# Gate biases in one stacked pass, and an earlier split of the last expert's slabs

**Profiler page.** How to read it: one execution, slowest core, us unless ns; L and a number is a source line. 1 busy time by engine, 2 the same in 40 slices (tenths; PEclk the granted TensorE clock), 3 DMA queues, 4 the chain that set the end, 5 groups by cost and what they waited for, 6 DMA issues and landing times.

```text
span 1565.7 us, 17367 instructions
## 1 busy us (share of the span) xinstructions
PE 1520.9 (97%) x6858; PEld 1001.6 (64%) x6859; DVE 1194.4 (76%) x1059; ACT 1001.3 (64%) x774; POOL 191.8 (12%) x79
## 2 busy tenths in 40 slices
PE   7999999997899999999999999999999999999995
PEld 3444456555566776777777777776777777777763
DVE  4154356525798998888888888888888888888883
ACT  4123233113677777777777777777777777777773
POOL 0000000000121111111112211111111112111110
PEclk9999999995999999999999999999999999999998
DMA  6221111316799999999999999999999999999982
GB/s 227 90 86 54 54 54 54 118 41 228 273 392 361 375 374 367 378 372 372 371 373 369 363 381 358 381 369 379 370 370 369 375 377 363 374 353 382 376 305 75
DMA packets 91973, 458.20 MB, mean 293 GB/s; under 512 B 8752, under 2 KB 8880, under 8 KB 59056
## 3 DMA queue, kind: packets, MB, share of 16 engines
q1 hardware_dynamic: 82480, 428.24, 70.9%
q0 software_dynamic: 7168, 25.17, 7.3%
q10 hardware_dynamic: 2240, 3.64, 0.6%
HBM read 439.85 MB, written 19.27 MB: 293 GB/s over the span
## 4 chain that ended last, share of the span: by engine, by line
PE 92%; DVE 3%; ACT 1%; DMA 1%; issue 1%; POOL 0%; POOLq 0%; DVEq 0%; ACTq 0%
PE ps L1342 15%; PE ps L1347 15%; PE ps L1344 14%; PE ps L1148 12%; PE ps L1356 8%; PE ps L1361 7%; PE ps L1358 7%; PE ps L1262 4%; PE ps L1329 1%; PE ps L1370 1%; PE ps L1335 1%; PE ps L1322 1%; PE ps L1174 1%; DVE w_lo L989 1%; DMA HT<-h_rows,place_idx 1%
## 5 line engine op out<-in xcount | busy, mean ns | idle before, releaser
L989 DVE TENSOR_TENSOR w_lo<-ring,w_hi 128x2048 fp32r<-128x2048 f32 x384 | 869.7, 2285 | 129.0 <-PE ps L1347 82.2
L585 ACT ACTIVATE w_hi<-ring 128x2048 fp32r<-128x2048 f32 x384 | 731.7, 1915 | 208.7 <-PE ps L1347 182.0
L1342 PE MATMUL ps<-w_hi,ht_hi 128*96 128x512 f32 x1024 | 283.9, 399 | 4.0 <-issue 4.0
L1347 PE MATMUL ps<-w_lo,ht_hi 128*96 128x512 f32 x1024 | 278.2, 393 | 2.3 <-DVE w_lo L989 2.3
L1344 PE MATMUL ps<-w_hi,ht_lo 128*96 128x512 f32 x1024 | 277.8, 393 | 0.0
L1347 PEld LDWEIGHTS ps<-w_lo,ht_hi 128*96 128x96 f32 x1024 | 165.5, 162 | 73.9 <-DVE w_lo L989 3.2
L1344 PEld LDWEIGHTS ps<-w_hi,ht_lo 128*96 128x96 f32 x1024 | 165.6, 162 | 71.0
L1342 PEld LDWEIGHTS ps<-w_hi,ht_hi 128*96 128x96 f32 x1024 | 158.3, 162 | 63.8 <-issue 6.2
L419 POOL DMA_INDIRECT sums<-HT,place_row x32 | 64.4, 2011 | 935.0 <-ACT HT L621 901.9
L1148 PE MATMUL ps<-ring,HT 128*128 128x512 f32 x320 | 141.6, 600 | 0.3 <-ACT arena L471 0.3
L412 POOL DMA_INDIRECT HT<-h_rows,place_idx x32 | 124.3, 3883 | 123.4 <-DVE place_row L963 114.5
(11 more groups left out here) (221 smaller groups left out, 1055.8 us busy)
## 6 DMA issues: line engine op xcount, KB each, us to landing
ring<-in_w SPq DMA_DIRECT2D x384, 1024.0 KB, 7.6
ring<-in_w_in SPq DMA_DIRECT2D x6, 2048.0 KB, 7.8
ring<-in_w_out SPq DMA_DIRECT2D x2, 2048.0 KB, 7.9
X<-in_x SPq DMA_DIRECT2D x4, 512.0 KB, 6.2
ring<-in_w_in SPq DMA_DIRECT2D x4, 512.0 KB, 9.4
h_rows<-HT ACTq DMA_DIRECT2D x4, 512.0 KB, 2.6
sums<-X SPq DMA_DIRECT2D x4, 512.0 KB, 8.2
out<-sums SPq DMA_DIRECT2D x4, 512.0 KB, 5.5
```

Source lines behind the costliest of these rows:

```text
L585: nc.scalar.activation(w_hi[g % HIGHS][:, :], slot_of(g), ACT.Copy).then_inc(whi_ready, 1)
L989: TT(w_lo[g % LOWS][:, :], slot_of(g), w_hi[g % HIGHS][:, :].bitcast(f32), ALU.subtract).then_inc(wlo_ready, 1)
L1342: MM(ps[0:CAP, c, :], a_hi, hi[:, c * W:(c + 1) * W], start=k == 0, stop=False)
L1347: m = MM(ps[0:CAP, c, :], a_hi, lo[:, c * W:(c + 1) * W], start=False, stop=False)
```

**Old kernel.**

- median of 3 runs: 1569.85 us (1567.88 to 1571.28)
- the profiled execution: its time, its span: 1567.44 us, 1565.7 us
- TensorE (PE) busy: 1520.9 us, 97%
- VectorE (DVE) busy: 1194.4 us, 76%
- ScalarE (ACT) busy: 1001.3 us, 64%
- DMA, mean: 293 GB/s
- chain that ended last, by engine: PE 92%, DVE 3%, ACT 1%, DMA 1%

**Task.**

```python
logits = ht @ w_router + b_router
top_val, top_idx = lax.top_k(logits, 4)
gates = softmax(top_val)
# for each token and each of its four experts e
u   = h @ w1[e] + b1[e]
act = glu(u) * (lin(u) + 1)            # clamped SwiGLU
out += gate * (act @ w2[e] + b2[e])
```

**Modification.**

`b2` is loaded three times into 96 rows, earlier, and rounded to high parts; in the last 32 rows the low parts take their place. The gates are transposed three times side by side onto 96 rows and rounded to high parts; in the middle 32 rows their low parts take their place. One product over the 96 rows then gives high x high + low x high + high x low in one pass. All eight stand ahead of slab 0; the last two reuse banks 0 and 1. VectorE adds products 6 and 7 before the first slab split, and 4 and 5 after it. Apart from that, on ScalarE the high parts of slabs 380 and 381 come before that of the last activation, and on VectorE the low part of slab 380 comes before its low part. A few new semaphores are left out of the diff.

```diff
@@ -44,7 +44,7 @@
 SLOT_OF = [0, 1, 6, 7, 10, 11, 8, 9, 2, 3, 4, 5]
 HIGHS, LOWS = 4, 3
 PLACES = 4
-BIAS_BANK = [0, 1, 2, 3, 4, 5, 4, 5]
+BIAS_BANK = [0, 1, 2, 3, 4, 5, 0, 1]
 DIST = 896
@@ -208,7 +208,7 @@
         chose = cut(12288, TOPK * NB * NE, TOPK, NB * NE)
         gated = cut(12800, TOPK * NB * NE, TOPK, NB * NE)
         logits = cut(13312, NB * NE, NB, NE)
-        gts = cut(13568, NB * NE, NB, NE)
+        gts = cut(13568, NB * 3 * NE, NB, 3, NE)
         b1_sb = arena[:, 14336:14336 + W]
         over_key = cut(14336, (MAX_CHUNK - 1) * NE, MAX_CHUNK - 1, NE)
         posm = cut(14848, MAX_CHUNK * NE * NB, MAX_CHUNK, NE, NB)
@@ -220,8 +220,8 @@
         onehot = HT[:, 2 * D:2 * D + NB * CAP].rearrange("p (b c) -> p b c", b=NB)
         b1_hi, b1_lo = over("b1_hi", "HT", 2432, W), over("b1_lo", "HT", 2944, W)
         sel = over("sel", "HT", 3456, CAP)
-        gatesT = HT[0:NE, 3552:3552 + T]
-        b2_sb = HT[0:NE, D:2 * D]
+        gates_st, b2_st = over("gates_st", "HT", 3552, T), over("b2_st", "act_hi", 0, D)
+        b2_sb = arena[0:3 * NE, 8704:8704 + D]
 
         ps = ctx.enter_context(nc.psum_tensor("ps", [P, 8, W], f32))
...
@@ -361,7 +362,7 @@
                     if g == RING:
 
                         for b in range(NB):
-                            sp.wait_ge(bias_added, 2 * (b + 1))
+                            sp.wait_ge(bias_added, 2 * NB)
                             sp.dma_start(sums[b * P:(b + 1) * P, :], X[:, b, :]).then_inc(sums_begun, 16)
                         sp.dma_start(sums[T:T + CAP, :], X[0:CAP, 0, :]).then_inc(sums_begun, 16)
                     if g >= RING:
@@ -555,6 +556,9 @@
 
             act.dma_start(b1_sb, b1r).then_inc(b1_in, 16)
             act.dma_start(wr_sb, w_router.rearrange("a (k p) e -> p (a k) e", p=P)).then_inc(wr_in, 16)
+            act.wait_ge(mixT_done, 2 * NB)
+            for i in range(3):
+                act.dma_start(b2_sb[i * NE:(i + 1) * NE], b2.rearrange("a e d -> (a e) d")).then_inc(b2_in, 16)
 
             def h2T_out(b):
                 act.wait_ge(h2T_done, b + 1)
@@ -573,9 +577,11 @@
                     h2T_out(b - 1)
                 act.wait_ge(h2_ready, b + 1)
                 act.dma_start(h2_v[b], h2[:, b, :]).then_inc(h2_stored, 16)
+                if b == 1:
+                    act.wait_ge(b2_in, 48)
+                    nc.scalar.activation(b2_st[0:3 * NE, :], b2_sb, ACT.Copy).then_inc(b2hi_ready, 1)
             h2T_out(NB - 1)
             act.wait_ge(h2_stored, 16 * NB)
-            act.dma_start(b2_sb, b2.rearrange("a e d -> (a e) d")).then_inc(b2_in, 16)
 
             def w_high(g, s):
@@ -628,7 +634,7 @@
             act.wait_ge(lg_done, NB)
             w_high(2, 2)
             act.wait_ge(gT_done, 1)
-            nc.scalar.activation(gatesT[0:NE], ps[0:NE, 2, :], ACT.Copy).then_inc(gT_ready, 1)
+            nc.scalar.activation(gates_st[0:3 * NE, :], ps[0:3 * NE, 2, :], ACT.Copy).then_inc(gT_ready, 1)
             act.wait_ge(b1_in, 16)
             nc.scalar.activation(b1_hi[:, :], b1_sb, ACT.Copy).then_inc(b1hi_ready, 1)
             act.wait_ge(eye_ready, 1)
@@ -653,8 +659,9 @@
                         gate(p - 1)
                     if p == NE - 1 and s == 11:
                         gate(NE - 1)
+                    if p == NE and s == 1:
                         act_high(NE - 1, ht_hi[:, NE % 2, :])
-                    if 2 <= p < NE and s == 3 or p == NE and s == 0:
+                    if 2 <= p < NE and s == 3 or p == NE and s == 2:
                         act.wait_ge(slab_used, last_down(p - 2))
                         y_out(p - 2, (p - 2) % PLACES)
                     if p == 1 and s == 8 or 2 <= p < NE and s == 6:
@@ -914,6 +921,9 @@
                     TT(cell, bank(w if w < 4 else w % 2), cell, ALU.add).then_inc(res_ready, 1)
                 norm_x(b, NB + b)
                 h2_out(b)
+            v.wait_ge(b2hi_ready, 1)
+            TT(b2_st[2 * NE:3 * NE, :], b2_sb[2 * NE:3 * NE, :], b2_st[2 * NE:3 * NE, :].bitcast(f32), ALU.subtract
+               ).then_inc(b2lo_ready, 1)
             choose(0)
             choose(1)
             choose(2)
@@ -976,10 +986,12 @@
             places(0, 0)
             link(ins)
             link(TT(pairs, gated[:, 0:2, :], gated[:, 2:4, :], ALU.add))
-            TT(gts.rearrange("p b e -> p (b e)"), gated[:, 0, :], gated[:, 1, :], ALU.add).then_inc(gts_ready, 1)
+            one, two = (gated[:, k, :].rearrange("p (b e) -> p b e", b=NB).unsqueeze(2).to_broadcast([P, NB, 3, NE])
+                        for k in range(2))
+            TT(gts, one, two, ALU.add).then_inc(gts_ready, 1)
             v.wait_ge(gts_ready, 1)
             v.wait_ge(consts, 7)
-            nc.vector.tensor_copy(tokens[:, :, :, 2], gts.rearrange("p b e -> p e b")).then_inc(table_ready, 1)
+            nc.vector.tensor_copy(tokens[:, :, :, 2], gts[:, :, 0, :].rearrange("p b e -> p e b")).then_inc(table_ready, 1)
 
             def w_low(g):
@@ -1046,12 +1058,15 @@
 
             v.wait_ge(gate_done, 1)
             place_gates(0).then_inc(gate_read, 1)
-            for w in range(4):
+            v.wait_ge(gT_ready, 1)
+            TT(gates_st[NE:2 * NE, :], ps[NE:2 * NE, 2, :], gates_st[NE:2 * NE, :].bitcast(f32), ALU.subtract
+               ).then_inc(gTlo_ready, 1)
+            for w in (0, 1, 2, 3, 6, 7):
                 gate_bias(w)
             w_low(0)
             rows_low(0, 0)
-            gate_bias(4)
-            gate_bias(5)
+            for w in (4, 5):
+                gate_bias(w)
             v.wait_ge(b1hi_ready, 1)
             TT(b1_lo[:, :], b1_sb, b1_hi[:, :].bitcast(f32), ALU.subtract).then_inc(b1lo_ready, 1)
             w_low(1)
@@ -1065,8 +1080,6 @@
                     g = first_slab(p) + s
                     if g >= 2:
                         w_low(g)
-                    if p == 0 and s in (2, 3):
-                        gate_bias(4 + s)
                     if p + 1 < NE and s == 2:
                         if p:
                             v.wait_ge(hrT_done, p + 1)
@@ -1086,6 +1099,7 @@
                         act_low(p - 1, act_hi[:, :], act_lo[:, :])
                     if p == NE - 1 and s == 11:
                         act_row(NE - 1)
+                    if p == NE and s == 0:
                         act_low(NE - 1, ht_hi[:, NE % 2, :], ht_lo[:, NE % 2, :])
                     if p == 2 and s == 4:
                         for c in range(1, MAX_CHUNK):
@@ -1378,8 +1392,8 @@
 
             def gate_bias(w):
 
-                MM(bank(BIAS_BANK[w]), gatesT[:, w // 2 * P:(w // 2 + 1) * P], b2_sb[:, w % 2 * W:(w % 2 + 1) * W],
-                   start=True, stop=True).then_inc(bias_done, 1)
+                MM(bank(BIAS_BANK[w]), gates_st[0:3 * NE, w // 2 * P:(w // 2 + 1) * P],
+                   b2_st[0:3 * NE, w % 2 * W:(w % 2 + 1) * W], start=True, stop=True).then_inc(bias_done, 1)
 
             pe.wait_ge(consts, 7)
             pe.wait_ge(hot_ready, 1)
@@ -1388,20 +1402,22 @@
             m.then_inc(idx_done, 1)
             pe.wait_ge(gts_ready, 1)
             for b in range(NB):
-                m = TR(ps[0:NE, 2, b * P:(b + 1) * P], gts[:, b, :], ident[:, :])
+                m = TR(ps[0:3 * NE, 2, b * P:(b + 1) * P], gts[:, b, :, :].rearrange("p r e -> p (r e)"), ident[:, :])
             m.then_inc(gT_done, 1)
             pe.wait_ge(table_ready, 1)
             pe.wait_ge(idx_ready, 1)
             for b in range(NB):
                 m = MM(ps[0:CAP, 6, 2:3], onehot[:, b, :], tokens[:, 0, b, 2:3], start=b == 0, stop=b == NB - 1)
             m.then_inc(gate_done, 1)
-            pe.wait_ge(gT_ready, 1)
-            pe.wait_ge(b2_in, 16)
-            for w in range(6):
+            pe.wait_ge(gTlo_ready, 1)
+            pe.wait_ge(b2lo_ready, 1)
+            for w in range(2 * NB):
+                if w >= 6:
+                    pe.wait_ge(bias_added, w - 5)
                 gate_bias(w)
             pe.wait_ge(gate_read, 1)
             turn_rows(0)
-            pe.wait_ge(bias_added, 4)
+            pe.wait_ge(bias_added, 6)
 
             for p in range(NE + 1):
                 for s in range(slabs_of(p)):
@@ -1430,9 +1446,6 @@
                         up_bias(p)
                     if s == 0 and p + 1 < NE:
                         index(p + 1, p + 1)
-                    if p == 0 and s in (2, 3):
-                        pe.wait_ge(bias_added, 3 + s)
-                        gate_bias(4 + s)
                     if p == 1 and s == 5 or 2 <= p < NE and s == 2:
                         if p + 1 < NE:
                             pe.wait_ge(gates_read, p + 1)
```

More of the change, by code:

```diff
@@ L262, in build_layer @@
             "gts_ready", "gT_done", "gT_ready", "bias_done", "bias_added"))
-        n2_in, b1hi_ready, b1lo_ready, eye_ready, gate_done, gate_read, gates_read = (sem(n) for n in (
-            "n2_in", "b1hi_ready", "b1lo_ready", "eye_ready", "gate_done", "gate_read", "gates_read"))
```

(3 more changed lines are left out.)

**Forecast.** TensorE at 1.2 GHz was taken to end every wait at the router's handover and to pace later slabs. 4.5 + 5 + 1.3, about 11 us of 1569.85, gave 1559.0 us, 8 in 10 within 1554.5 to 1563.5.

**Effect.** The edit saved 0.57% of the run time.

| | before | changed |
|---|---|---|
| median of 6 runs each | 1568.51 us (1567.63 to 1571.28) | 1559.15 us (1557.8 to 1563.71) |
| ratio, 95% interval | | 0.9943 (0.9933 to 0.9953) |
| profiled execution: time, span | 1567.44, 1565.7 us | 1558.97, 1557.3 us |
| PE busy | 1520.9 us | 1513.0 us |
| DVE, ACT busy | 1194.4, 1001.3 us | 1196.8, 1002.4 us |

The median before was 1569.85 us over its first three runs and 1568.51 us over six; the difference of 9.36 us uses the latter.

The account below looks back on a forecast made before the run.

Parts of the forecast that it names:

- The half-clock price: Gate-bias products ahead of slab 0: one pass each at 1.2 GHz costs 0.43 us, eight in 3.4 us.
- two-pass products: Ahead of slab 0 in the kernel before: six gate-bias products, two passes each, take 10.53 us.
- Slab 0 comes 4.5 us earlier: Router's handover to the experts: cheaper gate-bias products, less VectorE's work, let slab 0 start near 380 us, 4.5 us earlier.
- the later start: Gate-bias products start 1.6 us later: VectorE subtracts low parts (gates 0.7 us, bias 0.4 us showing) and writes a wider table.
- Five us more among the slabs: From slab 0's start, without the two products and their adds among the slabs: 16 us in place of 21.1.
- The end gives 1.3 us: Slabs 380 onward: ScalarE's split waits behind the activation's, leaving gaps before three low parts; 1.3 us won.
- The gain is kept to the end: Slabs after the head: TensorE paces them, so the time gained earlier is kept to the end.
- the earlier store of the sums does no harm: Transfer of the gate-bias sums: leaves some 20 us earlier, claimed to do no harm.
- a clock that stays low, or rises early: After 372 us: half clock through five or more further slabs, near 1573 us (slower 0.03); earlier rise gives up to 2.5 us.

**Why the prediction was right, and which terms were off.**

The forecast was 1559.0 us; the median was 1559.15 us. Its sum was 11 us from a start of 1569.85 us, and the measured gain is 9.4 us from 1568.51 us: the closeness of the time is luck, as the gain was over-estimated by 1.5 us and the starting time by 1.3 us.

**The main cause.** The gate biases leave the slab stream, and one stacked pass makes them cheap enough to stand ahead of it. Eight float32 products ahead of slab 0 took 13.94 us at the half clock; stacked, the same eight took 3.78 us. With the products moved ahead but left in float32, the kernel took 1571.53 us against 1568.92 us (four of its ten runs took 1567.58 to 1569.16 us, the others 1571.41 us or more); stacked but with two of them left among the slabs, 1562.76 us; stacked and all moved ahead, 1559.98 us against the same 1568.92 us, and with the new order at the end 1559.15 us against 1568.51 us. So the stacking alone carries about two thirds of the gain (6.2 of 8.9 us), and the move pays only with it.

**The half-clock price** (0.43 us a product, eight in 3.4 us). Right: they start 0.43 us apart, but for the first two. The eight took 3.78 us in the chain of waits, 0.4 us more than forecast. The Trainium skill, "TensorE: Matmul & The Clock Gate", section "Wait — 56ns, not 53.3ns?", gives 426.7 ns for a product of 512 columns on the cold array; the trace agrees, with 1.71 us for four. The Trainium skill, "FP8 and Floating Point Precision", section "TensorE Precision Notes", says that true float32 takes four passes. The trace agrees in cost: it shows two instructions for each product, but 13.94 / 8 = 1.74 us a product, four times 0.43 us. To call them two-pass products, as the forecast did, counts instructions.

**Slab 0 comes 4.5 us earlier.** Mis-sized: 3.8 us. The way from the first gate product to slab 0 shrank from 14.01 to 7.85 us, 6.2 us, and 6.1 us were forecast (4.5 + 1.6). What was mis-sized is the later start: the forecast let the gate products start 1.6 us later; they started 2.37 us later. The low part of the bias held the router's third set of products back by 0.6 us, not 0.4 us: before, they followed on the turn of the last rows at once, and now their chain of waits goes through that subtraction and the first choice. The router's products then took 6.53 us, not 6.14 us; this part is scatter as much as effect, for the kernel with the float32 products moved ahead, which has the old router, took 6.88 us for them, and the three stacked kernels 6.53 to 7.01 us. Behind them the table three times as wide took 0.3 us more, and the subtraction of the gates' low parts with the waits around it 1.0 us, not 0.7 us.

**Five us more among the slabs.** Right: from slab 0's start to the start of slab 4's last part it went from 21.1 to 16.4 us, and 16 us was forecast; to that part's end it is 4.9 us less (22.25 to 17.35 us). With all eight products ahead of slab 0 in float32 the stretch fell by 4.8 us, with the products stacked and two left among the slabs by 1.2 us: what held slabs 3 and 4 was VectorE's add and split behind each bias product, and hardly the product.

**The end gives 1.3 us.** Mis-sized: 0.94 us. The forecast read the price off the gaps before TensorE's weight loads (0.62 us for one of three), and these are more than its products lose. Loads overlap products: in the kernel before, slabs 380 to 382 start 3.23 and 3.10 us apart (1537.41, 1540.64, 1543.74 us) and 2.78 us apart after the change, so the 0.62 us gap cost 0.45 us and the next 0.32 us, and slab 380's own start 0.18 us. With the stacked products ahead of slab 0 and only the order at the end put back, the stretch from the last activation's turn to the last product was 15.66 us again, in place of 14.73 us.

**The gain is kept to the end, and the earlier store of the sums does no harm.** The first holds from expert 3 on: TensorE is 8.61 us earlier there and at expert 31 (counted, as all such shifts here, from the last product of the input projection). The second missed a cost: the gather of expert 1's rows, which now shares the queues with the sums and the slabs behind them, took 11.4 us from issue to landing where it had taken 5.4 us. In the changed kernel's trace it still landed about 1 us before it was needed. With only the old order at the end put back it took 12.66 us and cost 0.8 us.

**The clock.** The forecast named a clock that stays low, or rises early, as what could move the time. Neither came: slab 0 ran at half clock in both. The clock rose 4.9 us after slab 0's start before the change and 5.7 us after it with the change, and 5.3 to 5.9 us after it in three further kernels, whose slab 0 started between 379.67 and 388.31 us. In these five traces moving slab 0 moved the rise with it. A second fall came instead, which the forecast did not have: the clock was at 1.2 GHz from 411.2 to 414.6 us, in slab 8. It cost 1.58 us (slab 8 took 5.01 us and not 3.43 us), and the same 1.58 us in the traces of the kernel with two stacked products left among the slabs and of the one with the float32 products moved ahead. At expert 3 the shift is none the smaller for it (8.61 us, and 8.69 us at slab 5) only because waits at slabs 14 and 26 were 0.5 and 0.9 us shorter in this trace than before.

**What to carry to other kernels.**

Price a small product twice: by its own time at the clock that is granted where it stands, and by what its reader does to the engine that feeds the main loop. A 0.25 us product among the slabs still held them up by the add behind it. A better place can be worth nothing until the product is cheap: moving the last two ahead cost 3.4 us in float32 and 0.85 us stacked. Ask what a cheaper form makes affordable. Read what a gap on TensorE costs from the starts of its products, not from the idle time before its weight loads, which overlap them.

**What the runs showed that was not expected.**

Work without gaps did not raise the clock. In the kernel with the float32 products moved ahead, 13.94 us of float32 products over 32 rows, one after the other, left it at 0.50, and it rose 5.9 us after the start of the slabs' products over 128 rows, which came after. The Trainium skill, "TensorE: Matmul & The Clock Gate", section "What's actually happening", says that the clock is granted by how busy TensorE has been; by that alone these 13.94 us should have raised it. Here the measurement decides: TensorE was busy throughout and the clock stayed at 1.2 GHz.

The clock also fell at the start of the expert loop, 0.5 to 0.7 us after TensorE had ended a wait of 2.0 us ahead of slab 8. All five traces have this wait of 2.02 us, and three have the fall: the changed kernel, the one with two stacked products left among the slabs, and the one with the float32 products moved ahead. The kernel before and the changed kernel with the old order at the end have none, and the latter's slab 8 starts at 410.73 us, the changed kernel's at 410.63 us. Why one falls and the other does not stays open. A fall costs 1.58 us in slab 8, so differences of a microsecond or two between two traces are within what this does.

A gather of rows took 5.4 us while little else was on the queues and 11.2 to 12.7 us while the sums and the slabs were: what leaves earlier can collide with what left alone before.
